# A hybrid layer's token mixer: memory queries projected last, the first tile's scores between their products

## The edit

The memory queries become the last unit instead of the fourth, and the eight products of banks that they take (two pieces, four banks) have the seven score levels of tile 0 between them. For that GpSimd, ScalarE and VectorE start on tile 0 while the last units are still projected, `work` is laid out anew so that what tile 0 needs isn't in the weight piece that is still in use, and tile 0's factors are kept in `mqT`, which the memory queries fill only afterwards. Steps 0 and 1 are written out by hand on each engine. Each half of `w_out` has a load and a scaling of its own; the first half is loaded when the first piece of the memory queries is used up. The gates move by two pieces, and two pieces of six take two gates. Level 0 multiplies with the first 64 keys alone. The scores with the own key, before a product of keys with queries for each head in the last level, become one product of a matrix of ones with `own_prod`, which GpSimd makes from k and q. The projection's barriers between it and the mixer go, apart from the waits that are written.

```diff
+        k_decayed, q_decayed = (work[:, n * 512:512 + n * 512].rearrange("p (h t) -> p h t", h=HEADS) for n in range(2))
+        fac = work[:, 1024:2560].rearrange("p (a n) -> p a n", a=3)
+        k_decayedT = work[:, 2560:3072].rearrange("p (h t) -> p h t", h=HEADS)
+        mixed = work[:, 3072:3072 + MIX + MEMW]
+        level_op = work[:, 4096:5120].rearrange("p (u n) -> p u n", u=2)
+        scoresT = work[:, 5120:6144].rearrange("p (u n) -> p u n", u=2)
+        state = work[:, 6144:6144 + MIX].rearrange("p (h d) -> p h d", h=HEADS)
...
+        own_prod = sb("own_prod", [P, HEADS * P // 2])
...
-        UNITS = ["mem_k", "mem_v", "g2", "mem_q", "k0", "k1", "q0", "q1", "g1", "v1", "v2"]
+        UNITS = ["mem_k", "mem_v", "g2", "k0", "k1", "q0", "q1", "g1", "v1", "v2", "mem_q"]
...
-        FIRST_K = 4
+        FIRST_GATE = PIECES.index(("k1", 0, 4))
+        GATES = ((0,), (1, 2), (3,), (4, 5), (6,), (7,))
+        LAST_MAIN = PIECES.index(("mem_q", 0, 4)) - 1
...
+        def factor_home(n):
+
+            if n < ITEMS:
+                return mqT[:, n % 3 // 2, n % 3 % 2 * 512:n % 3 % 2 * 512 + 512]
+            return fac[:, n % 3, :]
...
-            sp.wait_ge(job_filled, len(JOBS))
+            for n in range(2):
+                if n == 0:
+                    sp.wait_ge(piece_used, uses_until(LAST_MAIN + 1))
+                else:
+                    sp.wait_ge(job_filled, len(JOBS))
+                sp.dma_start(ring[:, n, :, :], w_o[:, :, n * 512:(n + 1) * 512]).then_inc(w_out_loaded[n], 16)
...
+            def own_products(t):
+
+                hold(pool, scores_filled, level_no(t, 0))
+                k_t, q_t = (heads_in(t, at).rearrange("p h (b x) -> p h b x", x=2)[:, :, :, 0] for at in (K_AT, Q_AT))
+                pool.tensor_tensor(own_prod.rearrange("p (h b) -> p h b", h=HEADS), k_t, q_t, ALU.mult).then_inc(own_ready, 1)
...
+            def second_pool():
+                pool.wait_ge(job_filled, len(JOBS))
+                exponent(1, "k")
+                exponent(1, 2)
+                exponent(1, 3)
+                root_of_heads(0)
+                own_products(1)
...
+            for lvl in range(3, LEVELS):
+                factor(0, lvl)
+            factor(0, "k")
+            factor(0, "q")
+            act.wait_ge(fac_used, ITEMS)
+            drain_bank("mem_q", 4)
+            factor(1, 0)
+            factor(1, 1)
+            scale_w_out(0)
+            drain_bank("mem_q", 6)
...
+            def first_dve():
+                dve.wait_ge(piece_low[1], (LAST_MAIN + 2) // 2 + 1)
+                dve.memset(scoresT[:, :, :], 0.0)
+                dve.memset(state[:, :, :], 0.0).then_inc(state_zero, 1)
+                dve.wait_ge(state_zero, 1)
+                for lvl in range(LEVELS - 2):
+                    keep(0, lvl)
+                    level(0, lvl + 2)
+                dve.wait_ge(piece_used, uses_until(LAST_MAIN + 1))
+                decay_keys(0)
+                decay_queries(0)
+                keep(0, 5)
+                level(1, 0)
+                drain_bank("mem_q", 5)
+                keep(0, 6)
+                level(1, 1)
+                drain_bank("mem_q", 7)
+                dve.wait_ge(drained["act"], DRAINS["act"])
...
                 for h in range(HEADS):
                     if lvl < LEVELS - 1:
+                        keys = P // 2 if lvl == 0 else P
...
-                        ins = pe.matmul(to, op[:, h, :], later_half, start=True, stop=True)
+                        ins = pe.matmul(to, op[:, h, 0:keys], later_half, start=True, stop=True)
...
                         pe.matmul(to[:, :, 1], op[:, h, :], of[:, :, 1], start=True, stop=True)
-                        ins = pe.matmul(to[:, :, 0], k_t[:, h, :], of[:, :, 0], start=True, stop=True)
+                if lvl == LEVELS - 1:
+                    pe.wait_ge(own_ready, t + 1)
+                    own = psum[g % 2][:, :].rearrange("p (n x) -> p n x", x=2)[:, :, 0]
+                    ins = pe.matmul(own, ones, own_prod[:, :], start=True, stop=True)
                 ins.then_inc(scores_filled, 1)
...
-                pe.wait_ge(w_out_scaled, 1)
                 for b in range(2):
                     pe.wait_ge(cat_taken[b], t + 1)
                 for n in range(2):
+                    pe.wait_ge(w_out_scaled, n + 1)
...
+            def queries_and_first_scores():
+                pe.wait_ge(drained["act"], drained_at("v2", 0))
+                pe.wait_ge(drained["dve"], drained_at("v2", 1))
+                pe.wait_ge(ones_built, 1)
+                for n, (i, b) in enumerate((i, b) for i in (LAST_MAIN + 1, LAST_MAIN + 2) for b in banks_of("mem_q")):
+                    if n < LEVELS:
+                        scores(0, n)
+                    if b == banks_of("mem_q")[0]:
+                        pe.wait_ge(piece_low[i % 2], i // 2 + 1)
+                    bank_products(i, b)
+
+            def second_scores():
+                scores(1, 0)
+                for who in ("act", "dve"):
+                    pe.wait_ge(drained[who], DRAINS[who])
+                memory_logits(0)
+                pe.wait_ge(state_zero, 1)
+                outputs(0)
+                decayed_keys_turned(0)
+                scores(1, 1)
+                probs_turned(0)
+                scores(1, 2)
+                memory_outputs(0)
+                state_products(0)
+                scores(1, 3)
+                memory_logits(1)
+                decayed_keys_turned(1)
+                scores(1, 4)
+                mixed_turned(0)
+                products_left = out_projection(0)
+                scores(1, 5)
+                probs_turned(1)
+                advance(products_left, LATE_STEPS[0])
+                scores(1, 6)
+                memory_outputs(1)
+                advance(products_left, LATE_STEPS[1])
+                return products_left
```

More of the change, by code:

```diff
@@ L293, in uses_until, with gates_at @@
             return sum(not ends_unit(j) for j in range(i + 1))
[L295 to L299, removed]
+        def gates_at(i):
+            return GATES[i - FIRST_GATE] if 0 <= i - FIRST_GATE < len(GATES) else ()
         GATE_JOBS = [(h, s) for h in range(HEADS) for s in range(2)]
@@ L321, in unit_result @@
                 return mqT[:, g, half], bank[:, :], 1.0
-            head = UNITS.index(unit) % 2 * 2 + g
+            head = int(unit[1]) * 2 + g
             at = (K_AT if unit[0] == "k" else Q_AT) + head * P
@@ L394, in hybrid_layer @@
         rows = [fac[:, 0:2, :].rearrange("p a n -> p (a n)"), mqT[:, 1, :]]
-        y_rows = [region_a[:, 3072:3072 + D], work[:, 1536:2560]]
+        y_rows = [region_a[:, 3072:3072 + D], work[:, 0:1024]]
         silu = [work[:, 5888 + u * FF:5888 + (u + 1) * FF] for u in range(2)]
@@ L747, in mix_pool @@
                     exponent(a + 1, "k")
-            for step in range(TILES + 2):
+            first_pool()
+            second_pool()
+            for step in range(2, TILES + 2):
                 mix_pool(*in_flight(step))
@@ L815, in split_high, with drain_bank @@
                 act.activation(piece_view(pieces[:, i % 2, 0, :], i), piece_view(raw_pieces[:, i % 2, :], i), ACT.Copy).then_inc(piece_high[i % 2], 1)
+            def drain_bank(unit, b):
+                act.wait_ge(job_filled, filled_at(unit, b))
+                dst, of, scale = unit_result(unit, b)
+                if unit == "g2":
+                    act.activation(rank_rows[:, (b + 4) % 8, :], psum[b][:, HALF_MIX:HALF_MIX + RANK], ACT.Copy)
+                act.activation(dst, of, ACT.Silu if unit in ("g1", "g2") else ACT.Copy, scale=scale).then_inc(drained["act"], 1)
             def drain_unit(unit):
@@ L819, in drain_unit @@
                     if drainer(unit, b) == "act":
[L820 to L824, removed]
+                        drain_bank(unit, b)
             for n in range(XT):
@@ L850, in gate_log_term, with factor, scale_w_out @@
                 act.activation(log_term[u], log_term[u], ACT.Ln, bias=1.0).then_inc(gate_log[u], 1)
-            for i in range(4, len(PIECES)):
-                if 5 < i + 1 < len(PIECES):
-                    split_high(i + 1)
-                if gate_at(i) is not None:
-                    gate_log_term(gate_at(i))
+            def factor(t, what):
+                n = item(t, what)
+                if what == "q":
+                    hold(act, fac_used, n - 2)
+                    act.activation(factor_home(n), blocks[:, t, B_AT:B_AT + KEY], ACT.Exp, scale=GATE_SCALE).then_inc(exp_ready, 1)
+                else:
+                    act.wait_ge(arg_ready, args_until(t, what))
+                    act.activation(factor_home(n), factor_home(n), ACT.Exp, scale=GATE_SCALE).then_inc(exp_ready, 1)
+            def scale_w_out(n):
+                act.wait_ge(out_gain_loaded, 16 * 8)
+                act.wait_ge(w_out_loaded[n], 16)
+                for k in range(MIX // P):
```

(163 more changed lines are left out.)

178 lines of the change are left out of this document (81 added, 97 removed).

## The program it belongs to

```python
proj = u @ w_in
q, k, v, g, r, mq = split_cols(proj, [512, 512, 768, 768, 16, 256])
gate_logit = r @ w_gate_up + b_gate
log_decay = log_sigmoid(gate_logit) / 16
# chunked gated linear attention, b = cumsum of log_decay in the chunk
scores[t, s] = sum_c q[t, c] * k[s, c] * exp(b[t, c] - b[s, c])     # s <= t
out = scores @ v + (q * exp(b)) @ state
state = state * exp(b_last) + (k * exp(b_last - b)).T @ v
o = rms_norm(out, out_gain) * silu(g)
# memory cross-attention
s = einsum('bthd,bmhd->bhtm', mq, k_mem) * 64 ** -0.5
mem_o = softmax(s) @ v_mem
h = x + concatenate([o, mem_o]) @ w_out
```

## Baseline

| what | value |
|---|---|
| time, median of three | 904.12 us (898.89 to 904.37) |
| profiled execution, its own time | 898.5 us |
| its span in the trace | 896.8 us |
| TensorE busy, share of the span | 88% |
| VectorE, ScalarE, GpSimd busy | 51%, 41%, 23% |
| mean granted TensorE clock | 0.937 |

### One profiled run, no edit

One profiled execution on the slowest core, in us unless ns is written; L12 is line 12 of the kernel. 1 busy time (PEld: TensorE's weight loads), 2 busy tenths in 40 slices (PEclk: granted clock), 3 DMA queues, 4 the chain that ended last, 5 costly groups with the idle time before them and its releaser, 6 DMA issues. The chain is left out here.

```text
span 896.8 us, 13028 instructions
## 1 busy us (share of the span) xinstructions
PE 789.2 (88%) x4078; PEld 647.3 (72%) x4079; DVE 454.1 (51%) x722; ACT 369.8 (41%) x610; POOL 209.9 (23%) x317
## 2 busy tenths in 40 slices
PE   5899999999999689999999999936999999999600
PEld 4798777789999577677768776425888888788500
DVE  5802323321111563655645643483976799664266
ACT  5613355532211354423323431502866688553122
POOL 2430000000000542434424420002312223111083
PEclk9999999999999688999999999966999999999955
DMA  8421111111110700113243314365898799965396
GB/s 309 141 52 50 45 48 48 35 36 52 37 53 1 281 2 1 71 48 118 93 167 118 109 65 156 117 235 187 307 394 307 260 387 403 377 242 217 120 320 248
DMA packets 61196, 140.26 MB, mean 156 GB/s; under 512 B 3744, under 2 KB 23232, under 8 KB 61152
## 3 DMA queue, kind: packets, MB, share of 16 engines
q1 hardware_dynamic: 51024, 104.41, 32.5%
q0 software_dynamic: 6528, 22.16, 7.3%
q10 hardware_dynamic: 3600, 13.11, 3.6%
HBM read 106.11 MB, written 33.55 MB: 156 GB/s over the span
## 5 line engine op out<-in xcount | busy, mean ns | idle before, releaser
L1780 PE MATMUL bank<-weight_parts,rowsT_parts 128*128 (+1 forms) x576 | 144.0, 400 | 2.2 <-DVE rowsT_parts L1405 1.4
L1520 PE MATMUL bank<-weight_pieces,xT_parts 128*128 128x384 f32 (+1 forms) x768 | 136.4, 337 | 0.6 <-DVE xT_parts L1064 0.5
L1520 PEld LDWEIGHTS bank<-weight_pieces,xT_parts 128*128 128x128 f32 x768 | 134.6, 188 | 1.3 <-DVE xT_parts L1064 0.8
L1780 PEld LDWEIGHTS bank<-weight_parts,rowsT_parts 128*128 128x128 f32 x576 | 107.5, 190 | 25.9 <-issue 2.0
L1687 PE MATMUL bank<-weight_ring,region_a 128*128 128x512 f32 x256 | 120.5, 602 | 1.8 <-DVE region_a L1260 1.0
L1520 PE MATMUL bank<-xT_parts,weight_pieces 128*128 128x512 f32 x480 | 111.6, 391 | 0.0
L1400 DVE TENSOR_TENSOR weight_parts<-staging,weight_parts x43 | 98.3, 2286 | 18.5 <-ACT weight_parts L973 17.3
L1520 PEld LDWEIGHTS bank<-xT_parts,weight_pieces 128*128 128x128 f32 x480 | 89.4, 188 | 24.3 <-issue 6.1
L726 POOL TENSOR_TENSOR work<-activations 128x256 f32<-128x256 f32 x56 | 39.6, 707 | 285.4 <-DVE activations L1077 241.2
L1069 DVE TENSOR_TENSOR weight_pieces<-work,weight_pieces 128x1024 fp32r<-128x1024 f32 (+2 forms) x30 | 32.6, 1085 | 124.0 <-ACT weight_pieces L815 123.9
L973 ACT ACTIVATE weight_parts<-staging x43 | 82.6, 1921 | 5.9 <-issue 3.5
(11 more groups left out here) (229 smaller groups left out, 1057.2 us busy)
## 6 DMA issues: line engine op xcount, KB each, us to landing
staging<-in_w_up SPq DMA_DIRECT2D x28, 1024.0 KB, 10.0
staging<-in_w_down SPq DMA_DIRECT2D x15, 1024.0 KB, 9.5
y_rows<-zeros SPq DMA_DIRECT2D x8, 1024.0 KB, 7.9
y_rows<-region_a ACTq DMA_DIRECT2D x12, 512.0 KB, 7.0
y_rows<-work ACTq DMA_DIRECT2D x12, 512.0 KB, 5.9
work<-in_gla_w_in SPq DMA_DIRECT2D x10, 512.0 KB, 3.4
work<-in_gla_w_in SPq DMA_DIRECT2D x12, 384.0 KB, 3.1
activations<-in_x SPq DMA_DIRECT2D x8, 512.0 KB, 8.4
```

The source lines that it names most:

```text
L1520: ins = pe.matmul(o, stationary, moving, start=(k0 + k == 0 and a + c == 0), stop=(k0 + k == KD - 1 and a == 1))
L1780: ins = pe.matmul(psum[2 + 4 * u][:, :], rowsT[u][:, a, p * KD // 2 + k, :], slot_of(p, b, slice(k * 2 * FF, (k + 1) * 2 * FF), e), start= ...
```

## Expected

The prediction took TensorE to bound the kernel except between the last projection product and about 350 us: 904.1 - 19.4 (that hole) - 3.2 (own-key product) + 1.5 (gate pairs) = 883 us, 8 times in 10 between 874 and 894.

## Timing with the edit

Change in run time: -2.5%.

| | kernel before | changed kernel |
|---|---|---|
| time, median | 901.82 us (898.89 to 904.37, 4 runs) | 878.44 us (877.12 to 881.51, 4 runs) |
| profiled execution, its own time | 898.5 us | 879.59 us |
| its span | 896.8 us | 877.4 us |
| mean granted TensorE clock | 0.937 | 0.947 |

The changed kernel takes 0.9747 of the time before, 95% interval 0.9699 to 0.9795. That is 23 us less, and 19.4 us less between the two profiled spans. A fourth run of the kernel before moved its median from 904.12 to 901.82 us.

A forecast was written before the change was run, and what follows sets the result against it.

The forecast's parts named there:

- the hole between projection and mixer: From the last projection product to about 350 us: moving the memory queries' eight bank products there was to save 19.4 us.
- the 25.4 us that TensorE lost: Between projection and about 350 us: 55 us less 29.6 us of work at full clock, lost to operand chain and clock.
- own-key product: Last level of every tile: half of its 16 products become one, 0.87 us to 0.45, saving 0.4 x 8 = 3.2 us.
- the chain GpSimd, ScalarE, VectorE: Makes each score operand; each bank product was to hide one turn, so tile 0's seven scores cost only their own products.
- Clock or chain: The two causes named for the 25.4 us: waiting for the operand chain, and the lower clock (0.61 and 0.80) that idling brings.
- A clock that hardly falls: In the stretch between projection and step 2: the assumption about TensorE's clock behind the 19.4 us saving.
- 6 us of the loss left: Tile 1's step, with tile 0's softmax chain, last bank drains and w_out scaling: 6 us of the loss was to stay.
- The halved keys of level 0: Level 0 of each tile: the forecast counted this as nothing.
- two gates in one piece: In the projection: a gate pair holds VectorE 13.7 us instead of 6.8, with drains behind it; charged at 1.5 us.
- three terms: The filled hole after the projection (19.4 us saved), the own-key product (3.2 us saved), and gate pairs (1.5 us charged).

## Afterwards

### Why the prediction held, and the term that it missed

The forecast was 883 us (874 to 894), a saving of 21.1 us; the measured time is 878.44 us against 901.82, 23 us less by the medians and 19.4 us less by the profiled spans. Against 900.10 us, the median of 19 further runs of the kernel before, it is 21.7 us less.

**Main cause: the hole between projection and mixer is closed.** The prediction took the 25.4 us that TensorE lost between 295 and 350 us, waiting or at a lowered clock, and gave 19.4 of them back. From the end of the last other unit to the start of step 2 (the first score level of tile 2), memory queries included, the work took 78.9 us before and 59.1 us after: 19.8 us, of which the own-key product is about 0.8 (two last levels, 0.41 us each at the full clock). The size of the term stands.

**The reason given for it was only part of the truth.** The prediction said that each bank product hides one turn of the chain GpSimd, ScalarE, VectorE. With the scores put behind the bank products again, and all else kept, the kernel took 889.07 us and the stretch 8.7 us more. So the interleaving is worth 8.7 of 19.8 us. The other 11.1 us stay without it: there the operands are started during the projection and the levels follow each other at once, where before TensorE stood for 5.7 us and then waited level by level, 13.0 us in all. What tile 0's seven levels lose when no bank products lie between them is mostly the clock (0.66 from 300 to 325 us), and then come 1.7 and 2.2 us of waiting for tile 1's first operand and the drain of the queries. How the 11.1 us divide among early start, new layout, own-key product and the rewritten step 1 wasn't tried.

**Clock or chain.** The prediction named both. Products that nobody reads, put into the gaps of the kernel before, brought the clock to 1.00 and the time from 900.10 to 893.34 us. So 6 to 7 of the 25.4 us were the clock by itself; the larger part needed other work to do in the gaps. The prediction put the low clock down to idling, and that is not all of it: with the scores put behind the bank products the clock fell to its lower level while TensorE did level products of 64 columns alone and had been idle for 0.3 us; with the bank products between them it was 0.98 from 300 to 325 us. So the bank products between the levels do two things here: they cover the chain and they keep the clock up.

**"A clock that hardly falls", and 6 us of the loss left: right in kind.** The clock in tile 1's step was 0.88 from 325 to 350 us, behind a wait of 2.33 us for VectorE's operand of level 4. In all, 3.1 us of waiting were left, and the products behind the longest wait took 8.7 us up to the last level, against 5.4 us without their wait where that gap was filled with unread products: 3.3 us more.

**The own-key product: 3.2 us forecast, 2.5 us measured alone** (897.63 against 900.10 us, ratio 0.9957, interval 0.9928 to 0.9986). The last level fell from 1.73 to 1.32 us as estimated. The halved keys of level 0, counted as nothing, take 0.1 to 0.2 us a tile off the level, yet two whole steps fell by 0.50 and 0.42 us. The forecast took the gain at full value in all eight tiles; in the kernel before with this product alone, tiles 0 and 1 together gave 0.2 us, as TensorE waits for operands there and the waits grew.

**The term that was mis-sized: two gates in one piece, 1.5 us forecast, 5.2 us measured.** The mechanism was the forecast one in kind, a drain that comes behind the second gate; the forecast reckoned it by VectorE, and the drain that TensorE waited for was ScalarE's. The second gate of the pair, with two table loads of 1.28 us, stands ahead of ScalarE's drain of bank 4, and TensorE waits 0.97 us for that drain, twice. These 1.9 us are near the 1.5 forecast. What was left out is what follows the wait: both times the next 48 products took 12.8 us (12.76 and 12.74) and not 11.2. With the pairs in the pieces that begin a unit, both waits and both slow pieces were gone, and the next stage started 5.7 us earlier (0.5 of that arose before the gates). The time fell by only 2.7 us to 875.70; the profiled execution took 2.3 us more than the changed kernel's between tile 5's router products and the experts, a part that scatters by as much (see the next paragraph).

**What the prediction could not see.** Between the two profiled executions, 19.8 us of the stretch less 5.0 us of later projection, and 2.0 us from the full steps, make 16.8 us up to tile 5's router products; 2.3 us more came between these and the experts, where the change adds or removes almost nothing. In a repeat of the same changed kernel (878.83 us) that part took 1.9 us longer. So it scatters from one execution to the next by about as much as the two kernels differ there, and isn't counted as a gain of the change. The forecast's three terms add up to 21.1 us, what the traces show of them to 16.8; that the measured time came as near to 883 us as it did, and on its low side, is in part luck.

### What to carry to other kernels

Where one stage ends at a barrier and the next begins with a long chain over several engines, the last block of independent matrix work belongs between the first links of that chain, and the other engines should start on it during the earlier stage; here the place between the products was worth 8.7 us, and the early start together with the new layout, the rewritten step 1 and the own-key product 11.1 us. A wait of one or two microseconds ahead of a long run of products should be priced with the slower products behind it, which mostly cost more than the wait itself (1.6 against 0.97 us, in five of six places). To learn what the clock alone is worth, fill the waits with products that nobody reads and look at the granted clock and the time together.

### What the runs showed of the hardware

- A wait of 0.97 us on TensorE was followed by products at the lower of the two clocks (granted 0.91 from 120 to 140 us and from 140 to 160 us, 12.8 us for 48 products in place of 11.2) in both places of the changed kernel and of its repeat, but only in one of two in the kernel with the scores put behind: there the first such wait left the piece at 11.16 us, the second brought 12.77. So a short wait may or may not cost the clock, at the same place in the same schedule.
- The clock fell also where TensorE hardly waited: with the score levels put behind the bank products it was 1.00 from 299 to 301 us and 0.50 from 303 to 305 us, after level products of 64 columns alone with 0.3 us of idle time.
- Products with an unused result held the clock at 1.00 through 50 us in which it had been 0.61 and 0.80.
- In fp32, four products of 64 columns with a weight load each took 0.84 us (362.13 to 362.97) and one product of 256 columns with a single load 0.48 us (362.97 to 363.45), for the same number of columns.
- Between tile 5's router products and the first product of the experts, the same code took 63.9 us in one execution of the changed kernel and 65.8 in another.
